# Moving the projection weights of the first stage behind the adaLN sums, in two column halves

## Chip, cores and metric

One Trainium2 chip, all 8 cores of it (cores 0 to 3 are one die, 4 to 7 the other). The metric is device microseconds of the slowest core for one execution. Every core runs the same program: it computes keys and values of all 512 tokens for itself and the output of its own 64 tokens.

## What is computed

One layer of a hybrid decoder, batch 1, 512 tokens, width 1024. Cut to what matters here:

```python
shift, scl, gate = split(c @ w_ada + b_ada, 3)      # c: (1, 1024)
h = x * (1 + scl) + shift                           # (512, 1024)
qa, ka, va, za, qb, kvb, gb, zb = split(h @ w_in)
o_a = dilated_attention(qa, ka, va); o_b = nsa_attention(qb, kvb, gb)
y = concat([o_a * silu(za), o_b * silu(zb)]) @ w_out
out = layer_norm(ALPHA * x + (1 + gate) * y)
```

The contraction over the width of 1024 is cut into KT = 8 steps of 128 rows. A product of full float32 precision is made of three matmuls of rounded operands: each operand is split in a rounded part ("hi") and a rest ("lo"), and the products are hi by hi, lo by hi and hi by lo.

## The kernel before

**The stream.** All large weights come through one list, `STREAM` (lines 66 to 75), of pieces of 128 x 1024 float32 (512 KB). SyncE issues them in the order of the list with `load` (L397 to L407). The first nine pieces have places of their own, the others go round a ring of NRAW = 15 places, so piece n waits in `raw_free` (L358) until piece n - 15 has been used. For step k of the first stage the pieces are `ash` (the rows of w_ada that give the 128 shifts of the step), `p1` (1024 columns of w_in: keys and values of the B mixer, and the first two column groups of K_A), `asc` (the rows that give the scales) and `x` (128 x 512, 256 KB). In step 0 there is one piece more, `f`, and the order there is ash, asc, x, f, p1. After `p1` of step 7 SyncE also issues `xo` (256 KB) and `gbw` (96 KB) (L413 to L415). Behind the stage come `ka` (two pieces), `q` (eight), `va` and others.

**VectorE** (L691 to L697) does, in step k from 1 on: `ada(k, 0)`, the product of `ash` with c and its sum along the row (L666), which gives the shift; `h_rest(k - 1)`, the lo part of h (L678); `split_lo(P1[k])`, the lo part of the weights (L655); and `ada(k, 1)`, the same sum with `asc`, which gives the scale. An engine takes its instructions in the order of the program.

**ScalarE** (L582 to L585) does `split_hi(P1[k])`, the rounded copy of the weights (L497); `h_rounded(k)`, the rounded h, which waits for `ada_set` of both sums of step k and for `x` (L558 to L561, its instruction is on L553); and `h_whole(k)`, the same unrounded (L563 to L567), which VectorE's `h_rest` takes.

**TensorE** (L976 to L985): each step has three passes over eight PSUM banks, in the order of `P1_BANKS` = 4, 5, 6, 7, 2, 3, 1, 0: hi weights by hi h, lo weights by hi h, hi weights by lo h. Banks 4 and 5 hold values and take columns 512 to 767, banks 6 and 7 take columns 768 to 1023, banks 0 to 3 take columns 0 to 511. `step` (L951) waits for `hh_set` (rounded h) and `hi_set` (rounded weights) ahead of the first pass, for the lo weights ahead of the second, for `hl_set` (lo h) ahead of the third. In the last step (L987 to L996) the first pass is followed by one in which the two other products of a bank stand side by side, so both waits stand ahead of it. The step before the first has the piece `f` (L962 to L975); its banks are copied out by ScalarE (L581) and VectorE (L690) ahead of the stage's step 0. After the stage come `project_keys(0)` (L998, its first matmul on L902), `project_keys(1)` with the query projection inside it, and the rest.

```python
            for k in range(1, KT):
                split_hi(P1[k])
                h_rounded(k)
                h_whole(k)
```

Of the kernel before, what the change touches and what calls it, by code (L numbers as in the profile page):

```python
# [24 lines left out]
ACT = mybir.ActivationFunctionType  # L25
# [9 lines left out]
KT = D // P  # L35
# [30 lines left out]
STREAM = []  # L66
for _k in range(KT):

    STREAM += [(u, _k) for u in (("ash", "p1", "asc", "x") if _k else ("ash", "asc", "x", "f", "p1"))]
STREAM += [("ka", m) for m in range(2)] + [("q", k) for k in range(KT)]  # L70
STREAM += [("va", 0)]
for _m in range(4):
# [3 lines left out]
PLACE = {u: n for n, u in enumerate(STREAM)}  # L76
# [36 lines left out]
def build(nc, stream, xo_in, xres_in, cols_in, crow, bgate, gbw_in, w2_in, ln_g, ln_b, consts, rows, out):  # L113
    with ExitStack() as ctx:
# [3 lines left out]
        def sem(name):  # L118
            return ctx.enter_context(nc.semaphore(name))
# [102 lines left out]
        def bank(b, a=0, n=512):  # L222
            return ps[:, 512 * b + a:512 * b + a + n]

        T_BANK, OB_BANK, S_BANK = 0, 1, 2
        F_KEYS, F_VALUES = (0, 256), (256, 768)
        F_KA, F_VA, F_BANKS = (1, 0), (4, 5, 2, 3), (4, 5, 2, 3, 1, 0)
        QT_BANK, Q_BANK, VA_BANK = 0, 7, (4, 6, 7, 5)
# [16 lines left out]
        hi_set, lo_dve, lo_pool, w_used, plain_used = (sem(n) for n in ("hi_set", "lo_dve", "lo_pool", "w_used", "plain_used"))  # L245
        p1_done, ka_done, ka_set, v_ev, k_hi, k_lo = (
            sem(n) for n in ("p1_done", "ka_done", "ka_set", "v_ev", "k_hi", "k_lo"))
        f_in, f_hi, f_done, f_act, f_dve = (sem(n) for n in ("f_in", "f_hi", "f_done", "f_act", "f_dve"))
        bt_set, w1_used = sem("bt_set"), sem("w1_used")
        q_done, yq_set, qt_done, qd_his, qd_los = (sem(n) for n in ("q_done", "yq_set", "qt_done", "qd_his", "qd_los"))  # L250
# [14 lines left out]
        def slot(n):  # L265

            if n < IN_KT:
                return before_kt[:, PC * n:PC * (n + 1)]
            if n < EARLY:
                return tb[:, PC * (n - IN_KT):PC * (n - IN_KT + 1)]  # L270
            b = (n - EARLY) % NRAW
            return raw[:, PC * b:PC * (b + 1)]

        def landing(n):

            return early_in[n] if n < EARLY else raw_in[(n - EARLY) % NRAW]

        def landed(eng, u):

            n = PLACE[u]  # L280
            eng.wait_ge(landing(n), 16 if n < EARLY else 16 * ((n - EARLY) // NRAW + 1))
            return slot(n)
# [7 lines left out]
        def lo_wait(eng, n):  # L290

            eng.wait_ge(lo_pool if lo_on_pool(n) else lo_dve, lo_count(n))
# [24 lines left out]
        def part_free(eng, n):  # L317

            if n == PT_SLOT:
                eng.wait_ge(row_out, 16)  # L320
            elif RING.index(n) >= NHI:
                piece_used(eng, RING[RING.index(n) - NHI])
# [72 lines left out]
        @block.sync  # L395
        def _(sp):
            def load(n):  # L397
                if n >= EARLY + NRAW:
                    raw_free(sp, n - NRAW)
                if STREAM[n] == ("f", 0):  # L400
                    a, b = F_VALUES
                    sp.dma_start(slot(n)[:, a:b], stream[n][:, a:b]).then_inc(f_in, 16)
                    a, b = F_KEYS
                    sp.dma_start(slot(n)[:, a:b], stream[n][:, a:b]).then_inc(landing(n), 16)
                    return
                cols_of = slice(0, widths.get(STREAM[n][0], 4 * P if STREAM[n] == ("va", 0) else PC))
                sp.dma_start(slot(n)[:, cols_of], stream[n][:, cols_of]).then_inc(landing(n), 16)  # L407

            after_q = PLACE["q", 7] + 1
            sp.dma_start(c_row, crow[None, :]).then_inc(c_in, 16)  # L410
            for n in range(after_q):
                load(n)
                if n == PLACE["p1", KT - 1]:  # L413
                    sp.dma_start(xo, xo_in).then_inc(own_in, 16)
                    sp.dma_start(gbw, gbw_in).then_inc(gbw_sem, 16)  # L415
                if n == 13:

                    sp.wait_ge(row_set, 1)
                    sp.dma_start(rows, trow).then_inc(row_out, 16)

            load(after_q)
            for n in range(after_q + 1, len(STREAM)):
                load(n)
                if n == PLACE["w1", 1]:
                    sp.dma_start(w2[:, :], w2_in).then_inc(w2_loaded, 16)
                if n == PLACE["z", 7]:
                    sp.wait_ge(va_done, NT)
                    sp.dma_start(bg_row, bgate).then_inc(bg_in, 16)

            sp.wait_ge(lg_set, 8)  # L430
            sp.wait_ge(tc_set, 1)
            sp.dma_start(xres, xres_in).then_inc(res_in, 16)
            for half in range(2):
                f = slice(512 * half, 512 * half + 512)
                o = slice(OWN * half, OWN * half + OWN)
                sp.dma_start(lng[o, :], ln_g[f].partition_broadcast(OWN)).then_inc(late_in, 16)
                sp.dma_start(lnb[o, :], ln_b[f].partition_broadcast(OWN)).then_inc(late_in, 16)
            for half in range(2):
                f = slice(256 * half, 256 * half + 256)
                sp.wait_ge(y_set, half + 1)  # L440
                sp.dma_start(out[:, f], yy[:, f]).then_inc(out_done, 16)
            sp.wait_ge(out_done, 32)
# [46 lines left out]
        def _(act):  # L489
# [3 lines left out]
            def split_hi(n):  # L493
                src = landed(act, SPLIT[n])
                part_free(act, n)
                w = width(n)
                nc.scalar.activation(part(0, n)[:, w], src[:, w], ACT.Copy).then_inc(hi_set, 1)  # L497
# [60 lines left out]
            def h_rounded(k):  # L558
                src = landed(act, ("x", k))[:, 0:SEQ]
                act.wait_ge(ada_set, 2 * k + 2)  # L560
                scaled(hhv[:, k, :], src, k).then_inc(hh_set, 1)  # L561

            def h_whole(k):  # L563
                src = landed(act, ("x", k))[:, 0:SEQ]
                if k >= 2:
                    act.wait_ge(hl_set, k - 1)
                scaled(h_full[:, SEQ * (k % 2):SEQ * (k % 2) + SEQ], src, k).then_inc(hf_set, 1)  # L567
# [3 lines left out]
            w = slice(*F_VALUES)  # L571
            act.wait_ge(f_in, 16)
            nc.scalar.activation(part(0, F[0])[:, w], slot(at)[:, w], ACT.Copy).then_inc(f_hi, 1)
            w = slice(*F_KEYS)
            act.wait_ge(landing(at), 16)
            nc.scalar.activation(part(0, F[0])[:, w], slot(at)[:, w], ACT.Copy).then_inc(hi_set, 1)
            h_whole(0)
            split_hi(P1[0])
            for nth in range(0, 6, 2):
                act.wait_ge(f_done, nth + 1)  # L580
                nc.scalar.activation(first_part(F_BANKS[nth]), bank(F_BANKS[nth]), ACT.Copy).then_inc(f_act, 1)  # L581
            for k in range(1, KT):  # L582
                split_hi(P1[k])
                h_rounded(k)
                h_whole(k)  # L585
            split_hi(KA[0])
            values_b(0)
# [52 lines left out]
        def _(dve):  # L640
# [21 lines left out]
            def ada(k, s):  # L662

                src, b = landed(dve, (("ash", "asc")[s], k)), (b_sh, b1)[s]

                ins = nc.vector.tensor_tensor_reduce(out=src, in0=src, in1=c_bc[:, :], scale=1.0, scalar=b[:, k:k + 1],  # L666
                                                     op0=ALU.mult, op1=ALU.add,
                                                     accum_out=ss[:, 8 * s + k:8 * s + k + 1])
                ins.then_inc(ada_set, 1)
# [5 lines left out]
            def h_rest(k):  # L675

                dve.wait_ge(hf_set, k + 1)
                nc.vector.tensor_tensor(hlv[:, k, :], h_full[:, SEQ * (k % 2):SEQ * (k % 2) + SEQ],  # L678
                                        hhv[:, k, :].bitcast(F32), ALU.subtract).then_inc(hl_set, 1)
# [10 lines left out]
                nc.vector.tensor_copy(first_part(F_BANKS[nth]), bank(F_BANKS[nth])).then_inc(f_dve, 1)  # L690
            for k in range(1, KT):  # L691
                ada(k, 0)
                if k > 1:
                    h_rest(k - 1)
                split_lo(P1[k])
                ada(k, 1)
            h_rest(KT - 1)  # L697

            dve.wait_ge(own_in, 16)
            dve.wait_ge(ada_set, 2 * KT)  # L700
# [197 lines left out]
        def _(pe):  # L898
# [52 lines left out]
            def step(n, k):  # L951

                pe.wait_ge(hh_set, k + 1)
                pe.wait_ge(hi_set, n + 1)
                for which_w, which_h in ((0, 0), (1, 0), (0, 1)):
                    if which_w:
                        lo_wait(pe, n)
                    if which_h:
                        pe.wait_ge(hl_set, k + 1)
                    yield which_w, which_h  # L960
# [15 lines left out]
            for k in range(KT - 1):  # L976
                for which_w, which_h in step(P1[k], k):
                    for b in (6, 7, *F_BANKS) if k == 0 else P1_BANKS:
                        first = k == 0 and not which_w and not which_h
                        if first and b in F_BANKS:  # L980

                            nth = F_BANKS.index(b)
                            pe.wait_ge((f_act, f_dve)[nth % 2], nth // 2 + 1)
                        ins = key_value_products(b, P1[k], k, which_w, which_h, first, False)
                ins.then_inc(w_used, 1)  # L985

            n = P1[-1]  # L987
            pe.wait_ge(hh_set, KT)
            pe.wait_ge(hi_set, n + 1)
            for b in P1_BANKS:  # L990
                key_value_products(b, n, KT - 1, 0, 0, False, False)
            lo_wait(pe, n)
            pe.wait_ge(hl_set, KT)
# [413 lines left out]
```

## Time and profile before

| | us |
|---|---|
| median of 3 runs (lowest to highest) | 155.67 (155.56 to 156.02) |
| profiled execution, its own time | 156.98 |
| its span on the slowest core, core 6 | 155.2 |
| spans of the other cores | 153.0 to 153.9 |
| core 6: TensorE busy | 146.3 (94%) |
| core 6: VectorE busy | 95.2 (61%) |
| core 6: ScalarE busy | 57.1 (37%) |
| core 6: DMA, mean | 269 GB/s, 41.76 MB |

The profile is of one execution. The span is from the first to the last instruction of a core; the time of the execution lies 1.78 us above the span of its slowest core. Busy time of TensorE is modelled, so 100% busy means that matmuls follow one another without a gap that the trace shows. The profile names engines PE (TensorE), PEld (its weight loads), DVE (VectorE), ACT (ScalarE), POOL (GpSimd) and SP (SyncE).

### The profile page before, as it was taken

The numbers are of one execution on the slowest core, as the hardware profiler recorded it, in microseconds if no ns is written. First come the engines' busy times: TensorE is split into PE (matmuls) and PEld (weight loads), VectorE is DVE, ScalarE is ACT, GpSimd is POOL, SyncE is SP. The second block draws the span as 40 slices with busy tenths as digits, with TensorE's granted clock in tenths as the row PEclk, the third lists the DMA queues.
The fourth block names the chain that finished last, engine by engine and source line by source line (L and its number), as shares of the span: only waits on it lengthen the run. The fifth ranks groups of instructions, "written<-read, shape, count | busy, mean of one in ns | idle before, by whom it ended". The sixth has DMA issues, their size and how long they took to land.

```text
span 155.2 us, 2362 instructions; the slowest of 8 cores (153.0 to 155.2 us)
## 1 busy us (share of the span) xinstructions
PE 146.3 (94%) x894; PEld 103.4 (67%) x894; DVE 95.2 (61%) x172; ACT 57.1 (37%) x92; POOL 12.8 (8%) x22
## 2 busy tenths in 40 slices
PE   6999999999999897999999999999999999999940
PEld 4279887888888686885367776868654554474730
DVE  0084798778576855598045333639969966462363
ACT  3316615633633416900123561512735442244000
POOL 6100000000000000000130141092000000000000
PEclk9999999999999999999999999999999999999997
DMA  2899999999999999999974999999999999970002
GB/s 83 207 225 307 313 333 310 308 342 362 291 301 305 338 343 332 349 269 285 328 288 69 320 289 259 303 317 349 340 335 317 358 310 390 339 171 8 0 0 68
DMA packets 13507, 41.76 MB, mean 269 GB/s; under 512 B 1668, under 2 KB 2308, under 8 KB 13496
## 3 DMA queue, kind: packets, MB, share of 16 engines
q1 hardware_dynamic: 12740, 40.39, 81.9%
q10 hardware_dynamic: 756, 1.22, 3.5%
q8 instruction: 7, 0.11, 0.3%
q14 instruction: 4, 0.03, 0.1%
HBM read 41.31 MB, written 0.30 MB: 268 GB/s over the span
## 4 chain that ended last, share of the span: by engine, by line
PE 58%; DMA 20%; SPq 14%; DVE 4%; issue 1%; ACT 1%; DVEq 0%; ACTq 0%
DMA raw<-in_stream 20%; SPq L407 12%; PE ps L1015 9%; PE ps L902 7%; PE ps L903 6%; PE ps L904 6%; PE ps L1159 5%; PE ps L1271 4%; PE ps L1106 4%; PE ps L940 3%; PE ps L1123 2%; PE ps L1084 2%; DVE raw L666 2%; PE ps L1135 1%; PE ps L1067 1%
## 5 line engine op out<-in xcount | busy, mean ns | idle before, releaser
L655 DVE TENSOR_TENSOR raw_lo<-raw,w_hi 128x1024 fp32r<-128x1024 f32 (+2 forms) x9 | 11.8, 1311 | 8.8 <-ACT w_hi L497 8.7
L497 ACT ACTIVATE w_hi<-raw 128x1024 fp32r<-128x1024 f32 (+2 forms) x11 | 11.1, 1013 | 14.2 <-DMA raw<-in_stream 14.2
L511 ACT ACTIVATE lg<-lg,small 128x512 f32<-128x512 f32 x12 | 8.6, 720 | 17.8 <-DVE small L769 17.8
L769 DVE CUSTOM_DVE_ANT_0 lg<-ps,tb 128x512 f32<-128x512 f32 x12 | 8.2, 689 | 10.9 <-PE ps L1084 7.1
L1015 PE MATMUL ps<-raw,ho 128*64 128x512 f32 x64 | 14.8, 598 | 0.0
L940 PE MATMUL ps<-h_lo,w_hi 128*128 128x512 f32 x48 | 13.4, 393 | 0.0
L940 PE MATMUL ps<-h_hi,w_hi 128*128 128x512 f32 x48 | 12.5, 393 | 0.0
L902 PE MATMUL ps<-w_hi,h_hi 128*128 128x512 f32 x28 | 11.5, 410 | 0.0
L553 ACT ACTIVATE h_hi<-raw,small 128x512 fp32r<-128x512 f32 x6 | 4.9, 815 | 16.6 <-DVE small L666 16.6
L903 PE MATMUL ps<-raw_lo,h_hi 128*128 128x512 f32 x28 | 11.0, 392 | 0.0
L904 PE MATMUL ps<-w_hi,h_lo 128*128 128x512 f32 x28 | 10.9, 391 | 0.0
L940 PE MATMUL ps<-h_hi,raw_lo 128*128 128x512 f32 x36 | 10.1, 393 | 0.0
L666 DVE CUSTOM_DVE_ANT_0 raw<-raw,c_bc,cols 128x1024 f32<-128x1024 f32 x6 | 7.7, 1285 | 3.7 <-DMA raw<-in_stream 3.7
L476 POOL COPY tb<-tb 32x2048 f32<-32x2048 f32 x2 | 3.8, 1886 | 72.8 <-DMA tb<-bias_rows 72.7
L940 PEld LDWEIGHTS ps<-h_lo,w_hi 128*128 128x128 f32 x48 | 8.6, 189 | 1.4
L940 PEld LDWEIGHTS ps<-h_hi,w_hi 128*128 128x128 f32 x48 | 8.5, 189 | 1.4
L1015 PEld LDWEIGHTS ps<-raw,ho 128*64 128x64 f32 x64 | 4.2, 136 | 7.2 <-issue 7.0
L816 DVE SCALAR_TENSOR_TENSOR c_bc<-raw,cols,c_bc 128x1024 f32<-128x1024 f32 x7 | 8.9, 1279 | 0.1
L1106 PEld LDWEIGHTS ps<-ident,lg 128*128 128x128 f32 x48 | 5.3, 140 | 4.9 <-issue 2.8
L914 PE MATMUL ps<-ones 128*128 128x128 f32 x34 | 7.2, 398 | 1.4 <-POOL ones L447 1.4
L1159 PE MATMUL ps<-raw,blk 128*64 128x256 f32 x64 | 8.2, 389 | 0.0
L666 DVE CUSTOM_DVE_ANT_0 raw<-raw,c_bc,small 128x1024 f32<-128x1024 f32 x6 | 7.7, 1281 | 0.8 <-DMA raw<-in_stream 0.8
(192 smaller groups left out, 266.4 us busy)
## 6 DMA issues: line engine op xcount, KB each, us to landing
raw<-in_stream SPq DMA_DIRECT2D x61, 512.0 KB, 14.1
raw<-in_stream SPq DMA_DIRECT2D x7, 256.0 KB, 16.7
before_kt<-in_stream SPq DMA_DIRECT2D x3, 512.0 KB, 8.0
tb<-in_stream SPq DMA_DIRECT2D x3, 512.0 KB, 12.1
tb<-bias_rows ACTq DMA_DIRECT2D x4, 272.0 KB, 10.5
raw<-in_stream SPq DMA_DIRECT2D x2, 448.0 KB, 13.1
before_kt<-in_stream SPq DMA_DIRECT2D x2, 256.0 KB, 9.5
tb<-in_stream SPq DMA_DIRECT2D x1, 256.0 KB, 13.1
```

The costliest lines, as they stand in the source:

```text
L407: sp.dma_start(slot(n)[:, cols_of], stream[n][:, cols_of]).then_inc(landing(n), 16)
L497: nc.scalar.activation(part(0, n)[:, w], src[:, w], ACT.Copy).then_inc(hi_set, 1)
L655: nc.vector.tensor_tensor(part(1, n)[:, w], src[:, w], part(0, n)[:, w].bitcast(F32), ALU.subtract)\
L666: ins = nc.vector.tensor_tensor_reduce(out=src, in0=src, in1=c_bc[:, :], scale=1.0, scalar=b[:, k:k + 1], op0=ALU.mult, op1=ALU.add, accum ...
L816: nc.vector.scalar_tensor_tensor(out=gacc[:, :], in0=src, scalar=c_col[:, m:m + 1], in1=gacc[:, :], op0=ALU.mult, op1=ALU.add).then_inc(ga ...
L902: mm(dst, ah, bh, start=start, stop=False, skip_group_check=True)
L903: mm(dst, ah, bl, start=False, stop=False, skip_group_check=True)
L904: return mm(dst, al, bh, start=False, stop=stop, skip_group_check=True)
L940: return mm(bank(b), w[:, o:o + P], h[:, k, :], start=start, stop=stop, skip_group_check=True)
L1015: ins = mm(bank(b)[OWN * half:OWN * half + OWN, :], HO[:, k, :], piece[:, 512 * half:512 * half + 512], start=k == 0, stop=k == KT - 1)
L1106: ins = nc.tensor.transpose(bank(T_BANK, P * m, P), lg[:, o + P * m:o + P * m + P], ident[:, :])
L1159: ins = mm(bank(HID_BANK, CMP_HID * v, CMP_HID)[BW * side:BW * side + BW, :], BLK[:, v, 4 * c + k, :], piece[:, CMP_HID * k:CMP_HID * k + ...
```

## The change

From step 1 on, the list has `p1` last of its step (ash, asc, x, p1). Every `p1` piece, that of step 0 too, is loaded by two DMAs of 256 KB: columns 512 to 1023 first, with a semaphore for each step, then columns 0 to 511. ScalarE makes the rounded h first, then rounds the two halves by one instruction each, then makes the unrounded h. VectorE makes both sums first, then the lo weights, then the lo h of the same step. TensorE's first pass starts on banks 4 to 7 when the late columns are rounded, and waits for the rest ahead of banks 0 to 3.

```diff
-    STREAM += [(u, _k) for u in (("ash", "p1", "asc", "x") if _k else ("ash", "asc", "x", "f", "p1"))]
+    STREAM += [(u, _k) for u in (("ash", "asc", "x", "p1") if _k else ("ash", "asc", "x", "f", "p1"))]
...
+        FIRST_HALF, LATE_HALF = (0, 512), (512, 1024)
...
+                if STREAM[n][0] == "p1":
+                    a, b = LATE_HALF
+                    sp.dma_start(slot(n)[:, a:b], stream[n][:, a:b]).then_inc(p1_in[STREAM[n][1]], 16)
+                    a, b = FIRST_HALF
+                    sp.dma_start(slot(n)[:, a:b], stream[n][:, a:b]).then_inc(landing(n), 16)
+                    return
...
+            def first_stage_hi(k):
+
+                n = P1[k]
+                part_free(act, n)
+                w = slice(*LATE_HALF)
+                act.wait_ge(p1_in[k], 16)
+                nc.scalar.activation(part(0, n)[:, w], slot(PLACE["p1", k])[:, w], ACT.Copy).then_inc(p1_hi, 1)
+                w = slice(*FIRST_HALF)
+                src = landed(act, ("p1", k))
+                nc.scalar.activation(part(0, n)[:, w], src[:, w], ACT.Copy).then_inc(hi_set, 1)
...
-            split_hi(P1[0])
+            first_stage_hi(0)
...
             for k in range(1, KT):
-                split_hi(P1[k])
                 h_rounded(k)
+                first_stage_hi(k)
                 h_whole(k)
...
             for k in range(1, KT):
                 ada(k, 0)
-                if k > 1:
-                    h_rest(k - 1)
+                ada(k, 1)
                 split_lo(P1[k])
-                ada(k, 1)
-            h_rest(KT - 1)
+                h_rest(k)
...
             def step(n, k):
 
                 pe.wait_ge(hh_set, k + 1)
-                pe.wait_ge(hi_set, n + 1)
+                pe.wait_ge(p1_hi, k + 1)
                 for which_w, which_h in ((0, 0), (1, 0), (0, 1)):
                     if which_w:
+                        pe.wait_ge(hi_set, n + 1)
                         lo_wait(pe, n)
...
                     for b in (6, 7, *F_BANKS) if k == 0 else P1_BANKS:
+                        if not which_w and not which_h and b < 4:
+                            pe.wait_ge(hi_set, P1[k] + 1)
...
             pe.wait_ge(hh_set, KT)
-            pe.wait_ge(hi_set, n + 1)
+            pe.wait_ge(p1_hi, KT)
             for b in P1_BANKS:
+                if b < 4:
+                    pe.wait_ge(hi_set, n + 1)
                 key_value_products(b, n, KT - 1, 0, 0, False, False)
```

## Rows read from the trace of the kernel before

**Rows 1.** Chain of waits, core 6, its end of the stage: start, us, what

```profile
43.08 14.02 DMA raw<-in_stream
57.13 1.28 DVE raw L666
58.52 0.82 ACT h_hi L553
59.39 0.74 PE ps L936 x4
```

**Rows 2.** Spans and granted clocks of the two slowest cores

```profile
core 5: 153.9 us, clock 0.990
core 6: 155.2 us, clock 0.994
```

**Rows 3.** Timeline of core 6, TensorE: start, us, operation, idle before it

```profile
52.63 0.74 PE L936 MATMUL ps<-w_hi,h_hi 128*128 128x256 f32 x4 [0.55 <-ACT h_hi L553]
59.39 0.74 PE L936 MATMUL ps<-w_hi,h_hi 128*128 128x256 f32 x4 [0.91 <-ACT h_hi L553]
```

**Rows 4.** Timeline of core 5, TensorE: starts of steps 6, 7 and keys

```profile
52.51 0.64 PE L936 MATMUL ps<-w_hi,h_hi 128*128 128x256 f32 x4
...
58.09 0.65 PE L936 MATMUL ps<-w_hi,h_hi 128*128 128x256 f32 x4
...
63.65 0.39 PE L902 MATMUL ps<-h_hi,before_pt 128*128 128x512 f32 x1
```

**Rows 5.** Windows of core 5: busy of PE, PEld, DVE, ACT, POOL, PEclk, DMA

```profile
24.00:58.09 34.09, 34.09 (x183) 29.01 (x182) 25.94 (x36) 15.89 (x20) 0.00 (x0) 1.00 1.00 320
...
63.65:147.00 83.35, 83.35 (x591) 52.98 (x589) 48.95 (x103) 27.47 (x53) 9.73 (x5) 1.00 0.87 273
```

**Rows 6.** Timeline of core 5, VectorE, steps 1, 2 and 7

```profile
19.94 1.28 DVE L666 CUSTOM_DVE_ANT_0 tb<-tb,c_bc,cols 128x1024 f32<-128x1024 f32 x1
...
21.14 1.22 DVE L655 TENSOR_TENSOR before_tb<-tb,w_hi 128x1024 fp32r<-128x1024 f32 x1
22.28 1.28 DVE L666 CUSTOM_DVE_ANT_0 tb<-tb,c_bc,small 128x1024 f32<-128x1024 f32 x1
...
26.23 1.23 DVE L655 TENSOR_TENSOR raw_lo<-raw,w_hi 128x1024 fp32r<-128x1024 f32 x1 [0.33 <-ACT w_hi L497]
...
58.67 0.69 DVE L678 TENSOR_TENSOR h_lo<-h_full,h_hi 128x512 fp32r<-128x512 f32 x1 [1.65 <-ACT h_full L553]
59.28 0.68 DVE L701 TENSOR_TENSOR ho<-lg,small 128x512 f32<-128x512 f32 x1
```

**Rows 7.** Timeline of core 5, ScalarE, steps 1 and 2

```profile
23.66 0.82 ACT L553 ACTIVATE h_hi<-tb,small 128x512 fp32r<-128x512 f32 x1 [3.23 <-DVE small L666]
24.38 0.80 ACT L553 ACTIVATE h_full<-tb,small 128x512 f32<-128x512 f32 x1
25.08 1.05 ACT L497 ACTIVATE w_hi<-raw 128x1024 fp32r<-128x1024 f32 x1
```

**Rows 8.** Timeline of core 6, ScalarE: rounded copies of 512 and 256 columns

```profile
12.80 0.63 ACT L573 ACTIVATE w_hi<-before_kt 128x512 fp32r<-128x512 f32 x1 [0.79 <-DMA before_kt<-in_stream]
13.34 0.40 ACT L576 ACTIVATE w_hi<-before_kt 128x256 fp32r<-128x256 f32 x1
```

**Rows 9.** Timeline of core 6, VectorE, the first sum of step 7

```profile
52.11 1.28 DVE L666 CUSTOM_DVE_ANT_0 raw<-raw,c_bc,cols 128x1024 f32<-128x1024 f32 x1 [0.45 <-DMA raw<-in_stream]
```

**Rows 10.** Core 6, issues and landings of `asc` and `x`, step 5

```profile
L407 SPq DMA_DIRECT2D raw<-in_stream x2: 768/1692/2617, 25.1 to 27.8; - x2
...
DMA to landing us min/median/max: 16.7/17.3/17.9
```

**Rows 11.** Core 6, issues and landings of `asc` and `x`, step 7

```profile
L407 SPq DMA_DIRECT2D raw<-in_stream x2: 657/682/708, 43.1 to 43.8; - x2
...
DMA to landing us min/median/max: 14.0/14.0/14.0
```

**Rows 12.** Windows of core 6, the stretch with both waits, columns as in rows 5

```profile
53.00:59.40 6.40, 5.49 (x31) 4.38 (x29) 3.53 (x6) 2.23 (x4) 0.00 (x0) 1.00 0.98 340
```

More of the change, by code:

```diff
@@ L247, in build @@
             sem(n) for n in ("p1_done", "ka_done", "ka_set", "v_ev", "k_hi", "k_lo"))
+        p1_in = [sem(f"p1_in{k}") for k in range(KT)]
+        p1_hi = sem("p1_hi")
         f_in, f_hi, f_done, f_act, f_dve = (sem(n) for n in ("f_in", "f_hi", "f_done", "f_act", "f_dve"))
```

## The prediction

> **What bounds the kernel now.** I read the chain of waits first. On core 6 it runs from the landing of `asc` of step 7 over VectorE's second sum and ScalarE's rounded h to TensorE, which starts step 7 at 59.39 [rows 1]; from there it is TensorE almost to the end. So core 6 was late because of a transfer. TensorE's timeline gives the size: waits of 0.55 ahead of step 6 and 0.91 ahead of step 7, together 1.46 us [rows 3]. Then the spans: core 6 is alone with 155.2, the next is core 5 with 153.9 [rows 2]. On core 5 TensorE has no gap that the windows show, neither in the stage (34.09 busy of 34.09) nor behind it (83.35 of 83.35) [rows 5]; one step takes 58.09 - 52.51 = 5.58 us and the keys start at 63.65 [rows 4]. The profiled time lies 1.78 above its slowest span (156.98 against 155.2); 153.9 + 1.78 = 155.7 is the median of the runs, 155.67. So I take it that in a usual run no core waits in this stage, and that core 5 stands for it: the stage is bound by TensorE at 5.58 us a step, with transfers just behind. Hence the order of the transfers, which the change improves, has 1.46 us to give on a core like 6 and nothing on one like 5.
>
> **What the change removes.** `p1` no longer stands ahead of `asc`, and `xo` and `gbw` come behind `x` of step 7. Rounded h can be made earlier by about one piece of 512 KB (1.6 us at 320 GB/s [rows 5]). That removes the 1.46 us of core 6, if nothing else is late.
>
> **What it adds: a loop between VectorE and ScalarE.** Before, VectorE did something between ScalarE's parts: its lo weights needed only `p1`, which was rounded ahead of any sum of the step that mattered. Now ScalarE rounds h(k), and so everything behind it in its queue, the weights too, only after both sums of step k; VectorE's next instruction, the lo weights, waits for both halves; and `ada(k+1, 0)` is queued behind lo weights and lo h. One round is then a sum of times with no cover:
> - first sum to second: 22.28 - 21.14 for the lo weights shows how an operation gives way to the next (1.14); for a sum, 21.14 - 19.94 = 1.20 [rows 6];
> - second sum to rounded h on ScalarE: 23.66 - 22.28 = 1.38 [rows 6, 7];
> - rounded h to the next on ScalarE: 24.38 - 23.66 = 0.72 [rows 7];
> - late half rounded to the next: 13.34 - 12.80 = 0.54 [rows 8];
> - first half rounded, 0.63 [rows 8], and 0.10 until VectorE starts (26.23 after an end at 25.08 + 1.05) [rows 6, 7]: 0.73;
> - lo weights, 1.14; lo h, 59.28 - 58.67 = 0.61 [rows 6]. The unrounded h ends 0.54 + 0.80 = 1.34 after the first half starts, earlier than VectorE is free for lo h (0.73 + 1.14 = 1.87), so it costs nothing.
>
> Sum: 1.20 + 1.38 + 0.72 + 0.54 + 0.73 + 1.14 + 0.61 = 6.32 us a step, of which VectorE works 4.2 and waits 2.1. TensorE needs 5.58. The loop becomes the bound, by 0.74 us a step.
>
> **The path on core 5.** The first sum of step 1 starts at 19.94 as before, since VectorE comes from the copies of the `f` banks. Rounded h of step 1 starts at 19.94 + 1.20 + 1.38 = 22.52, of step 7 six rounds later at 60.44. TensorE starts step 7 when the late half is rounded: 60.44 + 0.72 + 0.63 + 0.06 (59.39 against the end at 58.52 + 0.82 [rows 1]) = 61.85, against 58.09. In this last step both lo parts are wanted ahead of the second pass, 1.86 us (8 of 24 matmuls) later, at 63.71. Lo h is there at 60.44 + 0.72 + 0.54 + 0.73 + 1.14 + 0.69 + 0.06 = 64.32, so TensorE waits another 0.6. The 16 matmuls left take 5.56 x 16/24 = 3.71: the keys start at 68.03 against 63.65 [rows 4], **+4.4 us**. The splitting of ScalarE's copy (2 x 0.54 against about 0.97) is in this sum. In step 1 TensorE waits for nothing new (its late half is ready at 22.52 + 1.41 = 23.9, TensorE gets there at 58.09 - 6 x 5.58 = 24.6); the first wait, some 0.1 us, stands ahead of step 2, and each later one is 0.74.
>
> On core 6 the same sum from its own first sum, at 19.34, 0.60 us earlier, gives 67.4 against a start of the keys at 65.0: +2.4, to a span of 157.6. Core 5 is then the slowest: 153.9 + 4.4 = 158.3, and with the 1.78 **160.1 us**: +3.1 against the profiled 156.98, +4.4 (2.8%) against the median.
>
> **What the delay meets behind the stage.** Rounding and lo part of `ka` have to be done when the keys start; VectorE has the two operations for `ho` and the lo part left behind lo h (0.6 + 0.6 + 1.1 from about 64.2: 66.5 at the latest), so this is hidden, by 1.5 us; if the cover went, it would add what is missing. Behind 63.65 TensorE runs without a gap [rows 5], so there is no slack that could take up the delay: it passes to the end whole.
>
> **Transfers and queues.** On SyncE's queue there are 8 issues more (0.3 to 0.8 us each), ahead of landings that are 14 to 18 us behind their issue [rows 10, 11]: hidden. The waits for ring places: `p1` of a step is now released last of four, so the piece that waits for the end of step k moves back two places in the list, while `ash` and `asc` follow sums that are long done; at a step of 6.3 us the ring of 15 pieces (three and a half steps) still runs ahead. What is not shown is a `p1` in halves. Its bounds come from `x`, also 256 KB: in step 7 it landed (43.8 + 14.0) 0.7 us behind `asc` (43.1 + 14.0), less than the 0.82 that 256 KB take at 320 GB/s [rows 5, 11], so nothing; in step 5 it was 27.8 + 16.7 = 44.5 against 25.1 + 17.9 = 43.0, 1.5 us, or 0.7 too many [rows 10]: 1.4 a step. Between them I take 0.2 a half, 0.4 a step. Transfers then lose 3 us by step 7, but VectorE of core 6 now starts its first sum of step 7 at 19.34 + 6 x 6.32 = 57.3 where it had `ash` at 52.11 [rows 9]. The last half, without extra cost, lands where `x` did less what `xo` and `gbw` (352 KB, 1.15 us) took ahead of it, at 56.6, and its turn on ScalarE is at 61.1. The cover is 4.5 us, over 16 halves 0.28 us each. The Trainium skill ("DMA: Bandwidth & Descriptors", Anatomy of one DMA) gives each DMA a fixed 2.0 us beside its bytes: were that paid in series, the 8 added ones would cost 16 us. The sum here is without it.
>
> **Rivals.**
> 1. **The transfers become the bound.** If a half costs more than 0.28 us extra, the last half of step 7 lands behind its turn. At the upper bound of 0.7 it comes 56.6 + 16 x 0.7 = 67.8 on core 6, 6.7 late: 157.6 + 6.7 + 1.8 = 166; at 0.4, 1.9 late, 161.3 on such a core. For it: step 5 of core 6. Against it: step 7, and the 5 us of cover. Chance 0.07.
> 2. **Not slower.** VectorE's wait for ScalarE in each round is covered, since ScalarE takes the weights while the sums still run. It decides at a round of 5.58 us: then TensorE stays the bound, the 1.46 of core 6 go, and the time is that of core 5 now, 155.7, or a little under. For it: the halves do land early. Against it: the order of the two queues, which leaves 2.1 us of each round uncovered; 0.74 of them would have to vanish. Chance 0.04.
> 3. **The clock falls.** With a wait in each step TensorE could be granted 1.2 instead of 2.4 GHz. Each step spent so would take 11.1 us, 4.8 over the round: 165 for one, more for several. Core 6 had waits of 0.55 and 0.91 and kept 1.00 [rows 3, 12]. The Trainium skill ("TensorE: Matmul & The Clock Gate", A second HAM failure mode) says that frequent small gaps can make the clock swing between its levels; the trace here does not show it yet. Chance 0.03.
> 4. **The delay is partly taken up**, or the cross-engine steps are shorter than summed, by 0.3 a round: 157 to 158.3. Chance 0.08.
>
> **The numbers.** The loop as summed has 0.78. An error of 0.15 us a round makes 0.9 in six, and the lo h of the last step is worth 0.6 either way: 158.5 to 161.7. With most of rival 4 and the milder part of rival 1 the range is 157.8 to 161.9. A measurement of this kernel can tell about 0.3% from no change. Slower by more: 0.95; within: 0.03; faster: 0.02, as even rival 2 gives hardly more than the spread of the runs.
>
> **What would show it.** Right: VectorE's second sum, lo weights, lo h and next sum repeat every 6.3 us from step 2 on, with one idle of about 2.1 ended by ScalarE's copy of the first half, and no wait for a DMA; TensorE waits about 0.7 ahead of each step from 3 on, and 0.6 in the middle of step 7; all cores get longer, core 5 by about 4.4, core 6 by about 2.4; the clock stays. Wrong: steps of 5.6, or idles of VectorE and ScalarE that end with a landing.

## The result, and the profile after

The changed kernel takes 160.26 us (median of 4 runs, 160.23 to 160.34) against 155.84 for the kernel before, run beside it (155.56 to 156.19): a ratio of 1.0281, with a 95% interval of 1.0244 to 1.0319. Here and below, ratios leave out executions in a slower state, in which some cores show a lower granted clock, while the medians beside them count every execution. The profiled execution took 160.23, its longest span is 158.5 on core 2, and all eight cores got longer (157.1 to 158.5, after 153.0 to 155.2):

```profile
core 2: 158.5 us, clock 0.986
...
core 5: 157.1 us, clock 0.993
core 6: 158.0 us, clock 0.985
```

These are spans and mean granted clocks (compare [rows 2]). In both profiled executions the cores start VectorE's part of the stage up to 1.5 us apart, so one and the same core need not be the slowest twice: core 5 began it at 18.46 here, first of the eight, and at 19.94 before, last of the eight. Core 2 began it at 19.73.

**VectorE**, timeline of core 2 in the changed kernel, one round and what follows it (start, us, operation, idle before it and what ended it; the second row is the second sum):

```profile
38.60 1.28 DVE L686 CUSTOM_DVE_ANT_0 raw<-raw,c_bc,cols 128x1024 f32<-128x1024 f32 x1
...
39.81 1.28 DVE L686 CUSTOM_DVE_ANT_0 raw<-raw,c_bc,small 128x1024 f32<-128x1024 f32 x1
...
43.15 1.22 DVE L675 TENSOR_TENSOR raw_lo<-raw,w_hi 128x1024 fp32r<-128x1024 f32 x1 [2.06 <-ACT w_hi L581]
44.30 0.68 DVE L698 TENSOR_TENSOR h_lo<-h_full,h_hi 128x512 fp32r<-128x512 f32 x1
44.90 1.28 DVE L686 CUSTOM_DVE_ANT_0 raw<-raw,c_bc,cols 128x1024 f32<-128x1024 f32 x1
...
56.15 1.23 DVE L675 TENSOR_TENSOR raw_lo<-raw,w_hi 128x1024 fp32r<-128x1024 f32 x1 [2.46 <-ACT w_hi L581]
```

From sum to sum it is 44.90 - 38.60 = 6.30 us. In this stage no operation of VectorE waits for a transfer; it waits once a round, 2.06 us, and ScalarE's copy of the first half of the weights (L581) ends the wait. Before, the idles of VectorE that the rows show were of 0.33 to 1.65 us, some ended by ScalarE and one by a transfer [rows 6, 9].

**ScalarE**, timeline of the same core and round:

```profile
41.19 0.82 ACT L562 ACTIVATE h_hi<-raw,small 128x512 fp32r<-128x512 f32 x1 [3.73 <-DVE small L686]
41.92 0.61 ACT L578 ACTIVATE w_hi<-raw 128x512 fp32r<-128x512 f32 x1
42.44 0.62 ACT L581 ACTIVATE w_hi<-raw 128x512 fp32r<-128x512 f32 x1
42.96 0.80 ACT L562 ACTIVATE h_full<-raw,small 128x512 f32<-128x512 f32 x1
```

ScalarE waits 3.73 us for the second sum; then it works the four instructions off without a gap. This is what to see in the two timelines: each engine is idle while the other works.

**TensorE**, timeline of core 2, the starts of steps 3, 4 and 7, the second pass of step 7 and the keys (compare [rows 3, 4]):

```profile
36.38 0.71 PE L954 MATMUL ps<-w_hi,h_hi 128*128 128x256 f32 x4 [0.46 <-ACT w_hi L578]
...
42.67 0.71 PE L954 MATMUL ps<-w_hi,h_hi 128*128 128x256 f32 x4 [0.48 <-ACT w_hi L578]
...
61.96 0.71 PE L954 MATMUL ps<-w_hi,h_hi 128*128 128x256 f32 x4 [0.51 <-ACT w_hi L578]
...
64.41 0.47 PE L954 MATMUL ps<-raw_lo,h_hi 128*128 128x256 f32 x2 [0.35 <-DVE h_lo L698]
...
68.18 0.39 PE L920 MATMUL ps<-h_hi,before_pt 128*128 128x512 f32 x1
```

A step is 42.67 - 36.38 = 6.29 us in place of 5.58. The keys start at 68.18, after 63.65 on core 5 and 65.0 on core 6 before. Windows of core 2 (the last three numbers are the granted clock, the share of the DMA engines and GB/s) show the rest of it:

```profile
24.00:60.00 36.00, 33.77 (x177) 27.17 (x176) 25.04 (x35) 13.70 (x22) 0.00 (x0) 1.00 0.96 288
68.18:147.00 78.82, 78.82 (x547) 49.66 (x547) 47.26 (x100) 27.49 (x53) 9.75 (x5) 1.00 0.88 278
```

TensorE has gaps in the stage and none behind it, and the clock stays at 1.00 of 2.4 GHz in both, with gaps in every step. From the start of the keys to the end it is 158.5 - 68.18 = 90.3 us, as on core 5 before (153.9 - 63.65 = 90.3): the delay passes to the end whole.

### The profile page after: what moved, and what is told of

Same layout as the page of the kernel before. It is cut to its first block, busy times and chain, and to the rows that moved or that the text cites. A ratio compares the mean times of both kernels' runs of the same rounds, so it can differ in the third digit from the quotient of the medians.

```text
span 158.5 us, 2389 instructions; the slowest of 8 cores (157.1 to 158.5 us)
## 1 busy us (share of the span) xinstructions
PE 147.7 (93%) x894; PEld 103.2 (65%) x894; DVE 93.2 (59%) x172; ACT 57.0 (36%) x100; POOL 12.8 (8%) x22
## 4 chain that ended last, share of the span: by engine, by line
PE 66%; DVE 22%; ACT 6%; issue 4%; POOL 0%; DVEq 0%; ACTq 0%; POOLq 0%
DVE raw L686 9%; PE ps L1038 9%; PE ps L920 7%; PE ps L922 6%; PE ps L921 6%; PE ps L1182 5%; PE ps L932 5%; PE ps L1294 4%; DVE raw_lo L675 4%; PE ps L1129 4%; DVE h_lo L698 3%; ACT w_hi L578 3%; PE ps L1146 2%; ACT w_hi L581 2%; PE ps L939 2%
## 5 line engine op out<-in xcount | busy, mean ns | idle before, releaser
L675 DVE TENSOR_TENSOR raw_lo<-raw,w_hi 128x1024 fp32r<-128x1024 f32 (+2 forms) x9 | 10.4, 1151 | 14.0 <-ACT w_hi L581 12.7
L932 PEld LDWEIGHTS ps<-ones 128*128 128x128 f32 x34 | 7.1, 320 | 1.6 <-POOL ones L456 1.4
L954 PE MATMUL ps<-w_hi,h_hi 128*128 128x256 f32 x32 | 5.5, 295 | 2.6 <-ACT w_hi L578 2.6
L954 PEld LDWEIGHTS ps<-w_hi,h_hi 128*128 128x128 f32 x32 | 4.4, 188 | 5.1 <-ACT h_hi L562 4.4
```

Source lines behind the costliest of these rows:

```text
L675: nc.vector.tensor_tensor(part(1, n)[:, w], src[:, w], part(0, n)[:, w].bitcast(F32), ALU.subtract)\
L932: mm(bank(WARM_BANK, 0, P), ones[:, :], ones[:, :], start=True, stop=True)
L954: ins = mm(bank(b, 256 * t, 256), h[:, k, o:o + P], w[:, 512:768], start=start and t == 0, stop=stop, skip_group_check=True)
```

## The experiments

Theory A: the loop VectorE - ScalarE - VectorE sets the step, 6.3 us. Theory B, rival 1 of the prediction: late transfers set it. Eight kernels were run, the changed one among them. Four variants were run twice, because in the first runs the granted clock was lower. Each of the three groups of runs was on another chip, with the kernel before beside it.

### First runs: at a granted clock of 0.81

`e1_next_sum_first` moves VectorE's first sum of the next step into the wait:

```diff
+            ada(1, 0)
             for k in range(1, KT):
-                ada(k, 0)
                 ada(k, 1)
+                if k < KT - 1:
+                    ada(k + 1, 0)
                 split_lo(P1[k])
                 h_rest(k)
```

> VectorE makes the first sum of step k+1 ahead of the lo weights of step k, in the time in which it waited for ScalarE; all else as in the changed kernel. Theory (the loop VectorE - ScalarE - VectorE, 6.3 us a step): the 1.20 of the sum falls into the 2.06 of idle, the round shrinks to about 5.1, TensorE is the bound again at 5.58 a step, and the time falls back to 155.5 to 156.5. Rival 1 (transfers, made slow by 256 KB pieces): the round is set by landings, so nothing is gained: 160. Rival 3 (clock): some of it returns only if waits do, so no figure of its own.

`e2_one_dma` loads `p1` whole (with it ScalarE's copy of the late half waits for the whole piece; that line is not shown):

```diff
-                    a, b = LATE_HALF
-                    sp.dma_start(slot(n)[:, a:b], stream[n][:, a:b]).then_inc(p1_in[STREAM[n][1]], 16)
-                    a, b = FIRST_HALF
-                    sp.dma_start(slot(n)[:, a:b], stream[n][:, a:b]).then_inc(landing(n), 16)
+                    sp.dma_start(slot(n), stream[n]).then_inc(landing(n), 16)
```

> p1 of every step is loaded by one DMA of 512 KB instead of two of 256 KB; ScalarE still rounds it in two halves, in the changed order. Theory: the weights have landed long before ScalarE comes to them, so halving the transfer neither helps nor costs: 160.0 to 160.5. Rival 1 (the halves are dear): at least 1 us faster than the changed kernel, 159 or less.

`e3_weights_before_h` changes ScalarE's order:

```diff
-                h_rounded(k)
                 first_stage_hi(k)
+                h_rounded(k)
                 h_whole(k)
```

> ScalarE rounds the two halves of the weights ahead of h, as in the kernel before; stream, DMAs and VectorE as in the changed kernel. Theory: the weights are rounded while VectorE sums, so lo weights follow the second sum at once and VectorE waits only about 0.6 for the unrounded h: round 1.20 + 1.38 + 0.72 + 0.83 + 0.61 = 4.74, under TensorE's 5.58; time 155.7 to 156.8, the upper end if the last half lands late. Rival 1: 160, as all transfers are as in the changed kernel.

`e4_whole_before_weights` lengthens the round:

```diff
                 h_rounded(k)
-                first_stage_hi(k)
                 h_whole(k)
+                first_stage_hi(k)
```

> ScalarE makes the unrounded h between rounded h and the weights, so that 0.71 us more stand in the round. Theory: the round goes from 6.29 to 7.0; six rounds and the last step's own wait give 7 x 0.71 = 5.0 us: 165.2, and 164.5 at least. Rival 1 (landings set the pace): the 0.71 falls into a wait and the time stays near 160.3.

**Measured**, as ratios to the kernel before, which took 162.71 there: 1.0034 (1.0007 to 1.0061), 1.0048 (1.0030 to 1.0067), 1.0018 (1.0001 to 1.0035) and 1.0283 (1.0255 to 1.0310), times 163.46, 163.45, 163.11 and 167.51. The expected times were missed, as was the reference they stood on. Core 1 of `e2_one_dma`, a window and two starts of steps on TensorE:

```profile
30.00:60.00 30.00, 30.00 (x143) 26.15 (x143) 20.66 (x29) 11.58 (x19) 0.00 (x0) 0.81 0.99 298
```

```profile
43.76 0.70 PE L951 MATMUL ps<-w_hi,h_hi 128*128 128x256 f32 x4
...
50.08 0.70 PE L951 MATMUL ps<-w_hi,h_hi 128*128 128x256 f32 x4
```

At 0.81 a step of TensorE takes 6.32 us by itself: it has no gap in this window, and the same 6.32 stands in `e3_weights_before_h`, which has no loop of 6.3. So the loop costs next to nothing; only `e4`, with its round of 7, sticks out. Its ratio is a mixed one: from 40 us on its cores had a clock of 1.00 again, as the last section shows. This speaks for theory A (the loop has a length of its own, and shows where TensorE is shorter), but it tells little of A against B, since late transfers would be covered too. So the same kernels were run again, with the changed kernel beside them.

### Second runs: at a granted clock of 1.00

> The changed kernel itself, beside the variants. In the first four experiments the granted clock of the stage was 0.81, for the kernel before too (162.7 us), so that a step of TensorE took about 6.9 us and not 5.58. Theory (the loop costs 6.3 us a step, whatever TensorE does): at a granted clock of 1.00 the ratio to the kernel before is again 1.028; at 0.81 TensorE's 6.9 covers the loop's 6.3 and the ratio is 1.000 to 1.006. Rival 1 (transfers): the ratio does not depend on TensorE's clock in this way, as landings take what they take; at 0.81 it would be nearer to 1.0 as well, but VectorE would wait for landings.

Measured: 160.42, ratio 1.0288 (1.0257 to 1.0320). The changed kernel repeats. The step of about 6.9 us at 0.81 in this expectation was 5.58 divided by 0.81; the rows above have 6.32.

> The same kernel as e4_whole_before_weights, once more. At a clock of 1.00, theory: seven times 0.71 above the changed kernel, 165.2; rival 1: 160.3. At 0.81 the round of 7.0 is just over TensorE's 6.9, and the difference to the changed kernel is small in the steps at 0.81.

Measured: 165.37, ratio 1.0608 (1.0577 to 1.0639), which is 4.95 above the changed kernel where 5.0 was expected. The timeline of VectorE on core 3 has the lo weights of two steps 7.00 apart:

```profile
39.28 1.23 DVE L675 TENSOR_TENSOR raw_lo<-raw,w_hi 128x1024 fp32r<-128x1024 f32 x1 [2.76 <-ACT w_hi L581]
...
46.28 1.23 DVE L675 TENSOR_TENSOR raw_lo<-raw,w_hi 128x1024 fp32r<-128x1024 f32 x1 [2.76 <-ACT w_hi L581]
```

The idle went from 2.06 to 2.76, by the 0.7 put in. What was put into ScalarE's part of the round, 0.71 from start to start, is paid seven times over: in the changed kernel the loop is the bound, and B does not hold for it.

> The same kernel as e1_next_sum_first, once more, to have it beside the changed kernel on one chip. At a clock of 1.00, theory: round about 5.1, TensorE the bound, 155.5 to 156.5. Rival 1: 160. At 0.81 neither shows, and the time is that of the kernel before within 0.5%.

> The same kernel as e3_weights_before_h, once more. At a clock of 1.00, theory: 155.7 to 156.8; rival 1: 160.

**Measured:** `e1b` 160.68, ratio 1.0310 (1.0266 to 1.0353); `e3b` 159.74, ratio 1.0244 (1.0211 to 1.0277). Theory A had promised 155.5 to 156.8 for both and fell short: with the loop gone, almost nothing came back. On core 6 of `e1b`, VectorE's first sum of step 7 waits for its piece, and with it the lo weights of step 6, which this variant has put behind that sum; TensorE waits for these in the middle of step 6:

```profile
55.03 1.28 DVE L686 CUSTOM_DVE_ANT_0 raw<-raw,c_bc,cols 128x1024 f32<-128x1024 f32 x1 [3.59 <-DMA raw<-in_stream]
```

```profile
57.60 1.11 PE L956 MATMUL ps<-raw_lo,h_hi 128*128 128x256 f32 x4 [2.00 <-DVE raw_lo L675]
```

Core 6 of `e3b`, the longest waits, and TensorE at the start of step 7:

```profile
ACT w_hi L578 <- DMA raw<-in_stream: 18.8, 6, 3.8
DVE raw_lo L675 <- ACT w_hi L581: 10.9, 6, 2.8
```

```profile
60.21 0.74 PE L954 MATMUL ps<-w_hi,h_hi 128*128 128x256 f32 x4 [0.97 <-ACT h_hi L562]
```

The releaser is now `in_stream`: the transfers. And the spans of the cores spread again, 154.7 to 158.6 in `e1b`, where in the changed kernel they lay within 157.1 to 158.5. So there are two bounds, one just under the other, and the question became what made the transfers late: the halves or the order.

### Third runs: halves or order (clock 1.00)

`e2b_one_dma`, `e5_one_dma_weights_before_h` and `e6_one_dma_next_sum_first` put the edit of `e2_one_dma` on the changed kernel, on `e3b` and on `e1b`. `e7_before_with_halves` is the kernel before, with this alone (the line that makes the semaphores is left out):

```diff
+                if STREAM[n][0] == "p1":
+                    sp.dma_start(slot(n)[:, 512:1024], stream[n][:, 512:1024]).then_inc(p1_in[STREAM[n][1]], 16)
+                    sp.dma_start(slot(n)[:, 0:512], stream[n][:, 0:512]).then_inc(landing(n), 16)
+                    return
...
+                if SPLIT[n][0] == "p1":
+                    act.wait_ge(p1_in[SPLIT[n][1]], 16)
```

> The changed kernel with p1 by one DMA of 512 KB, as e2_one_dma, hoped to meet a granted clock of 1.00. Theory A (the loop bounds, transfers of halves lie hidden just under it): 160.0 to 160.5, and every landing of the stage's end earlier by 2 to 3 us. Theory B (halves set the time of the changed kernel): 158.5 or less.

Measured: 160.39, ratio 1.0294 (1.0241 to 1.0347). As theory A has it: on core 6 the weights of step 7 had landed whole at 57.1 (42.0 + 15.1), where their last half had landed at 59.5 in the changed kernel, and the time stayed. Faster transfers do not help the changed kernel.

> e3b (ScalarE rounds the weights ahead of h, which takes the loop away) and p1 by one DMA. e3b came to 159.7 with ScalarE waiting for landings of the halves. If the halves are what made those late: 156.0 to 157.3. If the new order (p1 last of its step) did it: 159 to 160 again.

Measured: 158.28, ratio 1.0172 (1.0107 to 1.0237).

> e1b (first sum of the next step ahead of the lo weights) and p1 by one DMA. e1b came to 160.7 with VectorE waiting for ash of the next step. If the halves made it late: 156.0 to 157.8, a little above e5, as the lo weights of step k still stand behind a landing of step k + 1. If the order did it: 159.5 or more.

Measured: 158.12, ratio 1.0148 (1.0095 to 1.0201). Both lie between the two expectations. By the ratios, which each go to a kernel before on the same chip, the removed halves gave back about 2.5 us on `e1b` (1.0310 to 1.0148) and 1.1 us on `e3b` (1.0244 to 1.0172); the intervals of the second pair overlap. Some 2.3 to 2.7 us over the kernel before stay, with `p1` whole and the loop gone.

> The kernel before, and of the change only that each p1 is loaded by two DMAs of 256 KB (ScalarE waits for both, then rounds all of it at once). If halves cost 0.2 us each, asc of step 7 lands some 3 us later than before and TensorE waits for it, little of which was covered: 157.5 to 159.5. If halves cost nothing: 155.6 to 156.0.

Measured: 155.68, ratio 1.0001 (0.9972 to 1.0029). A miss: in the old order halves cost nothing that these runs can tell (0.3%). None of the variants is faster than the kernel before.

The windows of the stage show it directly. The last number of each row is GB/s, here for core 0 from 18 to 54 us, of the kernel before:

```profile
18.00:54.00 36.00, 35.93 (x194) 30.47 (x193) 28.08 (x40) 16.32 (x19) 0.00 (x0) 1.00 1.00 314
```

of `e7_before_with_halves`:

```profile
18.00:54.00 36.00, 36.00 (x193) 30.75 (x192) 29.82 (x42) 17.46 (x22) 0.00 (x0) 1.00 1.02 321
```

of `e2b_one_dma`:

```profile
18.00:54.00 36.00, 34.42 (x182) 28.28 (x181) 25.36 (x37) 14.32 (x24) 0.00 (x0) 1.00 0.98 294
```

and of the changed kernel:

```profile
18.00:54.00 36.00, 34.42 (x182) 28.24 (x180) 25.01 (x37) 14.31 (x23) 0.00 (x0) 1.00 0.99 287
```

Over all eight cores (the mean of the eight rows of that window, and the lowest and highest):

| order of the stream | p1 by | kernel | GB/s |
|---|---|---|---|
| old | one DMA | before | 318 (313 to 327) |
| old | two | e7 | 318 (313 to 325) |
| new | one DMA | e2b | 294 (294 to 296) |
| new | one DMA | e5 | 294 (293 to 295) |
| new | one DMA | e6 | 294 (292 to 296) |
| new | two | changed | 284 (279 to 288) |
| new | two | e3b | 283 (279 to 286) |
| new | two | e1b | 282 (279 to 285) |

Among the kernels with the new order the program of VectorE and ScalarE plays no part: e2b, e5 and e6 differ in nothing else, nor do the three with halves. Halves alone play none either. With the new order the rate is 24 GB/s lower, and with halves a further 11, in the new order only. No run has the new list with the first stage's programs as they were, so what all six lower rows share beside the list (both sums of a step ahead of its lo weights, `p1` rounded in two halves) is not ruled out.

The DMA engines are busy 0.98 to 1.02 of the time in all four rows of core 0. Nor did SyncE issue too late for them. For the 512 KB pieces issued in that window, the last number is the median time in us from issue to landing, on core 0 of the kernel before and of `e2b_one_dma`:

```profile
raw<-in_stream SPq DMA_DIRECT2D x16, 512.0 KB, 14.3
```

```profile
raw<-in_stream SPq DMA_DIRECT2D x15, 512.0 KB, 17.9
```

Over the eight cores this median is 10.2 to 15.1 in the kernel before and 15.1 to 18.6 in `e2b`. So pieces waited longer between issue and landing with the new order, and the DMA engines were not short of issued work.

How much of the 2.3 to 2.7 us of `e5` and `e6` is this rate is not shown. In `e5` the piece that lands last in a step is also the one that ScalarE takes first, and in `e6` the lo weights of a step stand behind a landing of the next.

## Why the prediction was right

**Which core stands for a run: held for the longest span, not core by core.** It went by core 5, on which TensorE never waited, and not by core 6, the slowest of the profiled execution, with its 1.46 us of waits. The kernel before had medians of 155.84, 155.78 and 155.63 beside the runs at full clock. From core 6 alone the change would have looked 2.0 us cheaper (+2.4 against +4.4). The forecasts for single cores missed: the span of core 5 grew by 3.2 and not 4.4, that of core 6 by 2.8 and not 2.4. What the cores share is the time from VectorE's first sum of step 1 to the keys: 48.45 on core 2 (19.73 to 68.18) and 48.46 on core 5 (18.46 to 66.92). The longest span came out at 158.5 where 158.3 was forecast, from a first sum 0.21 earlier than the 19.94 taken and a way 0.36 longer than summed; these two partly cancel, and that part of the agreement is luck.

**The loop: held, and shown.** Summed 6.32 a round, measured 6.29 to 6.30 in five of six rounds of VectorE (TensorE's steps follow). `e4b` put in 0.71 and got 7 x 0.71. One round, from the lo weights of step 5 to those of step 6, was longer: VectorE's idle before the lo weights of step 6 is 2.46 where it is 2.06 elsewhere, and 2.45 to 2.46 stands there on all eight cores. The copy that is named as releaser had ended as in the other rounds (on core 2 at 55.02 + 0.62 = 55.64, the lo weights start at 56.15 and not at 55.74). The same place is longer in `e4b` too (3.17 against 2.76). The sum did not have these 0.40; their cause stays open.

**The waits of TensorE: the size in the trace differs, the step does not.** The prediction spoke of 0.74 of idle ahead of each step; the rows show 0.46 to 0.51. The step grew by 0.71 all the same. The modelled end of the last matmul lies 0.39 behind its start, while matmuls follow each other each 0.23, which hides 0.16; and the first four matmuls of a step spread over 0.55 and not 0.47. It is the distance of starts that can be added up. Small beside this: the 0.06 that the prediction read from [rows 1] for ScalarE to TensorE is 0.05 (59.39 - 59.34).

**The last step: held.** The second pass starts 64.41 - 61.96 = 2.45 after the first, predicted 1.86 + 0.6 = 2.46, and what ends the wait is the lo part of h. From the first sum of step 1 (19.73 on core 2) to the keys it is 48.45, predicted 48.09; the difference is about the odd 0.40.

**Nothing takes up the delay behind the stage: held**, with 90.3 us from keys to end in both kernels. Rival 4 is out.

**The transfers: the conclusion held, the reason did not.** The prediction put 0.2 us on each half, 3.2 by the end of the stage, and had the last half of step 7 on core 6 land at 59.8 with its turn at 61.1. Its DMA in the changed kernel (its issue is at 43.0), and ScalarE's copy of it:

```profile
DMA to landing us min/median/max: 16.5/16.5/16.5
```

```profile
61.42 0.62 ACT L581 ACTIVATE w_hi<-raw 128x512 fp32r<-128x512 f32 x1
```

So it landed at 59.5, with its turn at 61.42; the cover was 1.9 us and held. But the price was read as one of halves, from `x` [rows 10, 11], and by `e7` halves are free where they stand as before. The larger part of the lost rate (24 of 34 GB/s) came with the new order, which the prediction had counted as a gain only: 1.6 us for rounded h and 1.15 for the last half. Had the loop not been there, the forecast would have missed: `e1b` and `e3b` show that rival 2 (the loop covered) gives about 160 and not the 155.7 that it was priced at. The Trainium skill ("DMA: Bandwidth & Descriptors", Anatomy of one DMA) states the fixed 2.0 us for a DMA issued through GpSimd, while SyncE issues these. No such cost added up here: eight more DMAs changed `e7` by a factor of 1.0001.

**The clock: held** at 1.00 with a gap in every step. Rival 3 did not come about.

**What the change gave.** Rounded h was to come earlier. In fact rounded h of step 7 is made later: on core 6 at 60.18, after 58.52 before [rows 1]. Both sums of a step come behind the lo weights and the lo h of the step before in VectorE's queue, and those wait for ScalarE.

## What to carry to other kernels

When two engines hand work back and forth within a step, add up the round, start to start, over both queues in program order, and compare it with the step of the engine that should be the bound. Half idle engines (VectorE was busy 59% of the span) are no sign of slack if the idle of one is the work of the other. Removing the first bound shows the second: measure the rate of the transfers in the same window for each order of the stream before counting on an earlier landing.

## What was not expected of the hardware

- **With the same bytes in another order the rate was lower**, 294 GB/s a core in place of 318, on all cores, and 284 with some pieces halved, though halving in the old order did nothing. The kernels differ in which pieces follow one another, in which place of the ring each goes to, in how far ahead SyncE issues them, and in what all kernels with the new order share in their first stage; the runs do not tell these apart. It stays open.
- **On one chip the granted clock was 0.81 in most of the stage**, in the traces of `e1`, `e2` and `e3` (in `e2` on all cores from 30 us on). For the kernel before there is no trace from it, but the mean clock of its cores was 0.91 to 0.94 over the span, in place of 0.98 to 1.00 on the other two chips, and it took 162.71 in place of 155.6 to 155.8. 0.81 is neither of the two levels (1.2 and 2.4 GHz) and lies between them. The Trainium skill ("TensorE: Matmul & The Clock Gate", Part 1) tells of a limiter to 13/16 of the clock when three or more cores of a die run dense matmuls; 13/16 is 0.81, so the value agrees, while the runs at 1.00 had all eight cores just as busy and did not show it. A step took 6.32 us there, 1.13 times 5.58 and not 1/0.81 = 1.23 times. Whether it belongs to the chip or to the moment is not shown.
- **Where TensorE had gaps on that chip, the clock was at 1.00 again.** Core 4 of `e2_one_dma` and of `e4_whole_before_weights`, columns as in [rows 5]; between 40 and 60 us all eight cores of `e4` were at 1.00 and all eight of `e2` at 0.81:

```profile
40.00:50.00 10.00, 10.00 (x50) 8.77 (x49) 5.89 (x10) 5.13 (x8) 0.00 (x0) 0.81 1.00 306
```

```profile
40.00:50.00 10.00, 8.83 (x47) 7.07 (x45) 6.41 (x10) 3.29 (x6) 0.00 (x0) 1.00 0.97 288
```

- At 0.81 a change worth 2.9% elsewhere came to 0.5% (`e2_one_dma` against `e2b_one_dma`). A verdict on a loop holds for the clock at which it was taken.
